# First expert layer: gate and up matrices loaded side by side in pieces of 2 MB, down matrices in a ring of their own

## The edit

The host lays the gate and the up matrix of each expert side by side, so that one load brings both: 2 MB, 16 KB in each partition, in one of six homes that are pairs of W's slots. The down matrices (1 MB, 8 KB in each partition, as before) go round six homes of their own, the four scratch places, "rows" and "features". The loads of a group are now its pairs, then its downs. A pair's home comes free when the up product that reads it is done, where a gate's slot came free with the gate product. TensorE waits for a group's pairs ahead of the gate product. The order of the loads known ahead becomes: shared pair, four pairs, four downs, shared down. "scratch3" has a further wait. The loads for experts whose tokens overflow (left out below) read the new array too; they are not used unless a count is over zero.

```diff
@@ -83,22 +83,36 @@
 
 SLOTS, SLOT_WORDS = 12, 2048
 
-PLACES1 = list(range(12)) + ["scratch2", "scratch0", "scratch1", "scratch3", "rows", "features"]
-PIECES1 = [(-1, kind, 0) for kind in range(3)] + [(g, kind, j) for g, group in enumerate(GROUPS1) for kind in range(3) for j in range(len(group))]
+PAIRS1 = list(range(6))
+SINGLES1 = ["scratch2", "scratch0", "scratch1", "scratch3", "rows", "features"]
 SHARED_BEHIND = 3
-KNOWN_AHEAD = [p for p in PIECES1 if p[0] < 0 or GROUPS1[p[0]][p[2]][0] < STATIC1]
-KNOWN_AHEAD = [p for p in KNOWN_AHEAD if p != (-1, 2, 0)] + [(-1, 2, 0)]
-LOADS1 = KNOWN_AHEAD + [p for p in PIECES1 if p not in KNOWN_AHEAD]
-READ1 = [p for p in PIECES1 if p != (-1, 2, 0)]
-READ1.insert(READ1.index((SHARED_BEHIND + 1, 0, 0)), (-1, 2, 0))
-RING = {}
-for i, piece in enumerate(LOADS1):
-    RING[piece] = PLACES1[i] if i < len(PLACES1) else RING[READ1[i - len(PLACES1)]]
-
-SETS1 = [(-1, kind) for kind in range(3)] + [(g, kind) for g in range(NG1) for kind in range(3)]
+
+
+def in_reading_order(kind):
+
+    pieces = [(g, kind, j) for g, group in enumerate(GROUPS1) for j in range(len(group))]
+    at = pieces.index((SHARED_BEHIND + 1, kind, 0)) if kind else 0
+    return pieces[:at] + [(-1, kind, 0)] + pieces[at:]
+
+
+def known_ahead(piece):
+
+    return piece[0] < 0 or GROUPS1[piece[0]][piece[2]][0] < STATIC1
+
+
+READ1 = {kind: in_reading_order(kind) for kind in (0, 2)}
+KNOWN_AHEAD = [(-1, 0, 0)] + [(g, kind, j) for kind in (0, 2) for g in range(2) for j in range(2)] + [(-1, 2, 0)]
+assert sorted(KNOWN_AHEAD) == sorted(p for kind in READ1 for p in READ1[kind] if known_ahead(p))
+LOADS1 = KNOWN_AHEAD + [(g, kind, j) for g in range(2, NG1) for kind in (0, 2) for j in range(len(GROUPS1[g]))]
+RING, BEFORE = {}, {}
+for kind, homes in ((0, PAIRS1), (2, SINGLES1)):
+    for i, piece in enumerate([p for p in LOADS1 if p[1] == kind]):
+        BEFORE[piece] = READ1[kind][i - 6] if i >= 6 else None
+        RING[piece] = homes[i] if i < 6 else RING[BEFORE[piece]]
+
+SETS1 = [(-1, 0), (-1, 2)] + [(g, kind) for g in range(NG1) for kind in (0, 2)]
 SET_SIZE = [1 if g < 0 else len(GROUPS1[g]) for g, _ in SETS1]
 LANDED1 = {m: sum(SET_SIZE[i] for i in range(n % 12, n + 1, 12)) for n, m in enumerate(SETS1)}
-assert min(sum(SET_SIZE[n:n + 12]) for n in range(len(SETS1) - 11)) > len(PLACES1)
 RING_USES = [sum(SET_SIZE[n::12]) for n in range(12)]
 
 
@@ -202,6 +216,8 @@
         "b_routers": np.concatenate([inputs[name][0] for name in ("b_router", "b_router_group_2", "b_router_expert_2")]),
         "ada_bias_first": ada_rows_of(FIRST_ADA, inputs, (0, 1)),
         "ada_bias_later": ada_rows_of(LATER_ADA, inputs, (0,)),
+        "we_gate_up": np.concatenate([inputs[name][0].reshape(E1, P, KD * F1) for name in ("we_gate", "we_up")], 2),
+        "ws_gate_up": np.concatenate([in_long_rows(inputs[name][0]) for name in ("ws_gate", "ws_up")], 1),
         "w_ada_first": np.stack([np.stack([in_long_rows(ada[s][:, h * 512:(h + 1) * 512]) for h in range(2)]) for s in first]),
         "w_ada": np.stack([in_long_rows(ada[s]) for s in range(len(first), 6)]),
         "w_ada_2": np.stack([in_long_rows(w) for w in ada2]),
@@ -478,12 +494,15 @@
         spare1 = {"scratch3": scr[:, NS - 4 * SLOT_WORDS:NS - 3 * SLOT_WORDS], "scratch0": scr[:, NS - 3 * SLOT_WORDS:NS - 2 * SLOT_WORDS], "scratch1": scr[:, NS - 2 * SLOT_WORDS:NS - SLOT_WORDS],
                   "scratch2": scr[:, NS - SLOT_WORDS:NS], "rows": xn[:].rearrange("p a b -> p (a b)"), "features": hT_words}
 
-        def slot_words(piece):
-            s = RING[piece]
-            return W[:, s * SLOT_WORDS:(s + 1) * SLOT_WORDS] if s in range(SLOTS) else spare1[s]
+        def pair_words(piece):
+            s = 2 * RING[piece] * SLOT_WORDS
+            return W[:, s:s + 2 * SLOT_WORDS]
 
         def piece_view(piece):
-            return slot_words(piece).rearrange("p (k n) -> p k n", k=F1 // P if piece[1] == 2 else KD)
+            g, kind, j = piece
+            if kind == 2:
+                return spare1[RING[piece]].rearrange("p (k n) -> p k n", k=F1 // P)
+            return pair_words((g, 0, j))[:, kind * SLOT_WORDS:(kind + 1) * SLOT_WORDS].rearrange("p (k n) -> p k n", k=KD)
         assert NS - 5 * SLOT_WORDS >= SPARE2, SPARE2
         afar = {6: scr[:, NS - 3 * SLOT_WORDS:NS - SLOT_WORDS], 7: scr[:, NS - 5 * SLOT_WORDS:NS - 3 * SLOT_WORDS],
                 8: scr[:, NS - SLOT_WORDS:NS + SLOT_WORDS], 9: hx[:, 0:2 * SLOT_WORDS]}
@@ -603,8 +622,8 @@
                 g, kind, _ = piece
                 if g < 0:
                     sp.wait_ge(*((S["sh_gateup"], NB), (S["sh_down"], 1))[kind // 2])
-                elif kind < 2:
-                    sp.wait_ge(S["e1_gateup"], 2 * g + kind + 1)
+                elif kind == 0:
+                    sp.wait_ge(S["e1_gateup"], 2 * g + 2)
                 else:
                     sp.wait_ge(S["e1_down"], g + 1)
 
@@ -612,12 +631,14 @@
 
                 g, kind, j = piece = LOADS1[i]
                 place = RING[piece]
-                if i >= len(PLACES1):
-                    consumed(READ1[i - len(PLACES1)])
+                if BEFORE[piece]:
+                    consumed(BEFORE[piece])
                 elif place in ("scratch0", "scratch1", "scratch2", "scratch3"):
                     sp.wait_ge(S["branch_in"], 4)
                     sp.wait_ge(S["ada_summed"], 7)
                     sp.wait_ge(S["stream_used"], AT["w_out"] + 1)
+                    if place == "scratch3":
+                        sp.wait_ge(S["gates_made"], 2)
                 elif place == "rows":
                     sp.wait_ge(S["hs_part"], 8)
                     sp.wait_ge(S["hs_left"], 8)
@@ -625,15 +646,17 @@
                     sp.wait_ge(S["sh_gateup"], NB)
                 else:
 
-                    sp.wait_ge(S["stream_used"], AT[("adb4", "adb5", "w_out")[place // 4]] + 1)
-                if g < 0:
-                    src = A[("ws_gate", "ws_up", "ws_down")[kind]][0]
-                    src = rows(src) if kind == 2 else long_rows(src, KD)
-                else:
+                    sp.wait_ge(S["stream_used"], AT[("adb4", "adb5", "w_out")[place // 2]] + 1)
+                loaded = S[f"ring{SETS1.index(piece[0:2]) % 12}"]
+                if g >= 0:
                     at = GROUPS1[g][j][0]
                     expert = at if at < STATIC1 else sp.value_load(order[0:1, at:at + 1], min_val=1, max_val=E1) - 1
-                    src = long_rows(A[("we_gate", "we_up", "we_down")[kind]][0, expert], F1 // P if kind == 2 else KD)
-                sp.dma_start(piece_view(piece), src).then_inc(S[f"ring{SETS1.index(piece[0:2]) % 12}"], 16)
+                if kind == 0:
+                    sp.dma_start(pair_words(piece), A["ws_gate_up"] if g < 0 else A["we_gate_up"][expert]).then_inc(loaded, 16)
+                elif g < 0:
+                    sp.dma_start(piece_view(piece), rows(A["ws_down"][0])).then_inc(loaded, 16)
+                else:
+                    sp.dma_start(piece_view(piece), long_rows(A["we_down"][0, expert], F1 // P)).then_inc(loaded, 16)
 
             for i in range(len(KNOWN_AHEAD)):
                 load_piece(i)
@@ -643,8 +666,8 @@
 
             def ring_free(slots):
 
-                for piece in READ1[-len(PLACES1):]:
-                    if RING[piece] in slots:
+                for piece in READ1[0][-len(PAIRS1):]:
+                    if not {2 * RING[piece], 2 * RING[piece] + 1}.isdisjoint(slots):
                         consumed(piece)
 
             def over_loads(L, names):
...
@@ -1563,6 +1590,7 @@
             routed(1, 0, wr, E1)
             def landed(g, kind):
 
+                kind = kind // 2 * 2
                 pe.wait_ge(S[f"ring{SETS1.index((g, kind)) % 12}"], 16 * LANDED1[g, kind])
 
             def shared_gateup(b, half):
@@ -1579,10 +1607,10 @@
                     for f in range(2):
                         last = tr(PS[7][:, f * T + b * P:f * T + (b + 1) * P], a_sh[:, b, f * P:(f + 1) * P], ident[:])
                 last.then_inc(S["sh_turned"], 1)
+                landed(-1, 2)
 
             def shared_down():
 
-                landed(SHARED_BEHIND, 2)
                 for b in range(NB):
                     for h in range(2):
                         for f in range(2):
@@ -1590,8 +1618,7 @@
                                       start=False, stop=False)
                 last.then_inc(S["sh_down"], 1)
 
-            for kind in range(2):
-                landed(-1, kind)
+            landed(-1, 0)
             pe.wait_ge(S["gates_made"], 2)
             shared_gateup(0, 0)
             loads()
```

More of the change, by code:

```diff
@@ L657, in item @@
                     sp.wait_ge(S["over_done"], n + L)
-                    for dst, name in zip(over_weights(L), names):
-                        sp.dma_start(dst, long_rows(A[name][0, expert], dst.shape[1])).then_inc(S[f"over_loaded{L}"], 16)
+                    for n, (dst, name) in enumerate(zip(over_weights(L), names)):
+                        if L == 1 and n < 2:
```

(8 more changed lines are left out.)

## The program it belongs to

```python
s = jax.nn.sigmoid((hf @ w_router).astype(jnp.float32))
_, idx = lax.top_k(s + b_router.astype(jnp.float32), TOP_K)
...
y = (jax.nn.silu(xb @ we_gate[e]) * (xb @ we_up[e])) @ we_down[e]
return acc.at[rows].add(y * rw[:, None].astype(y.dtype)), None
...
shared = (jax.nn.silu(hf @ ws_gate) * (hf @ ws_up)) @ ws_down
```

## Baseline

| | |
|---|---|
| median of 3 runs | 1427.29 us (1423.78 to 1428.4) |
| the profiled execution, its own time | 1424.04 us |
| span of its trace | 1422.3 us |
| mean granted TensorE clock | 0.92 |
| PE busy | 1176.9 us, 83% of the span |
| DMA | 507.81 MB, mean 357 GB/s |
| chain that ended last, by engine | PE 52%, DMA 26%, DMA queue of SyncE 10%, DVE 7% |
| DMA issues of `in_we_gate`, `in_we_up`, `in_we_down` to W | 1024 KB each, 23.6, 23.3, 24.2 us from issue to landing |

### Profiler output for the unedited kernel

How to read it: one execution, slowest core, us unless ns; L and a number is a source line. 1 busy time by engine, 2 the same in 40 slices (tenths; PEclk the granted TensorE clock), 3 DMA queues, 4 the chain that set the end, 5 groups by cost and what they waited for, 6 DMA issues and landing times.

```text
span 1422.3 us, 21079 instructions
## 1 busy us (share of the span) xinstructions
PE 1176.9 (83%) x8938; PEld 606.4 (43%) x8938; DVE 364.9 (26%) x941; ACT 181.8 (13%) x370; POOL 89.6 (6%) x118
## 2 busy tenths in 40 slices
PE   5999989999999999989987999898475564655647
PEld 3664435655555555545546554454121221212212
DVE  1598765521111111101103144333010000100002
ACT  1210112411111111111113012022000000000000
POOL 2499000000000000000000000000000000000000
PEclk9999999999999999999998999999777886877878
DMA  9965994789999999999993323939999999999995
GB/s 389 347 263 234 419 423 162 300 358 417 420 420 419 420 420 420 420 421 419 421 427 153 137 100 131 387 129 383 428 428 428 427 428 429 427 428 427 428 425 221
DMA packets 51802, 507.81 MB, mean 357 GB/s; under 512 B 6445, under 2 KB 7637, under 8 KB 11001
## 3 DMA queue, kind: packets, MB, share of 16 engines
q1 hardware_dynamic: 49689, 503.07, 84.9%
q10 hardware_dynamic: 2016, 3.36, 0.7%
HBM read 505.34 MB, written 1.06 MB: 356 GB/s over the span
## 4 chain that ended last, share of the span: by engine, by line
PE 52%; DMA 26%; SPq 10%; DVE 7%; issue 2%; ACT 1%; POOL 1%; DVEq 0%; POOLq 0%; ACTq 0%
SPq L636 8%; PE PS L1610 7%; DMA W<-in_w_expert_gate 6%; PE PS L1786 6%; DMA W<-in_w_expert_up 4%; PE PS L1679 4%; PE PS L1620 4%; PE PS L1471 3%; PE PS L1445 3%; PE PS L1800 3%; PE PS L1070 2%; DMA scr<-in_w_expert_up 2%; DMA W<-in_w_expert_down 2%; DMA hx<-in_w_expert_down 2%; DMA hx<-in_w_expert_up 2%
## 5 line engine op out<-in xcount | busy, mean ns | idle before, releaser
L1786 PE MATMUL PS<-W,scr 128*32 128x512 f32 x640 | 144.7, 723 | 85.5 <-DMA W<-in_w_expert_gate 20.6
L1786 PE MATMUL PS<-scr 128*32 128x512 f32 x288 | 110.3, 734 | 63.0 <-DMA W<-in_w_expert_gate 31.9
L2311 DVE TENSOR_TENSOR scr<-scr,PS 128x256 f32<-128x256 f32 (+1 forms) x33 | 23.4, 710 | 522.4 <-PE PS L1786 264.3
L1610 PE MATMUL PS<-W,scr 128*32 128x256 f32 (+1 forms) x1968 | 140.1, 387 | 9.9 <-DMA W<-in_we_up 8.4
L1471 PE MATMUL PS<-scr 128*128 128x512 f32 x248 | 114.7, 605 | 0.0
L1610 PEld LDWEIGHTS PS<-W,scr 128*32 128x32 f32 (+1 forms) x1968 | 79.4, 116 | 70.1 <-issue 14.9
L1786 PEld LDWEIGHTS PS<-W,scr 128*32 128x32 f32 x640 | 34.9, 130 | 148.2 <-issue 103.1
L1445 PE MATMUL PS<-scr 128*128 128x128 bf16 x1536 | 91.8, 220 | 0.0
L915 ACT COPY scr<-PS 128x512 f32<-128x512 f32 x66 | 38.6, 586 | 409.8 <-PE PS L1445 407.1
L1445 PEld LDWEIGHTS PS<-scr 128*128 128x128 bf16 x1536 | 89.3, 98 | 1.0 <-issue 0.6
L1800 PE MATMUL PS<-W,scr 128*32 128x512 f32 x288 | 65.7, 677 | 15.1 <-DMA scr<-in_w_expert_down 7.8
(11 more groups left out here) (430 smaller groups left out, 1460.8 us busy)
## 6 DMA issues: line engine op xcount, KB each, us to landing
W<-in_we_up SPq DMA_DIRECT2D x47, 1024.0 KB, 23.3
W<-in_we_gate SPq DMA_DIRECT2D x44, 1024.0 KB, 23.6
W<-in_w_ada SPq DMA_DIRECT2D x10, 4096.0 KB, 14.8
W<-in_w_expert_gate SPq DMA_DIRECT2D x20, 2048.0 KB, 29.9
W<-in_w_expert_up SPq DMA_DIRECT2D x20, 2048.0 KB, 29.7
W<-in_we_down SPq DMA_DIRECT2D x39, 1024.0 KB, 24.2
W<-in_w_expert_down SPq DMA_DIRECT2D x16, 2048.0 KB, 32.2
scr<-in_w_expert_gate SPq DMA_DIRECT2D x10, 2048.0 KB, 26.4
```

The lines of the kernel that those rows point to most:

```text
L1610: m = mm(PS[4 + kind][at:at + size, 0:F1], hTe[:, k, at:at + size], piece_view((g, kind, j))[:, k, :], start=(k == 0), stop=(k == KD - 1))
L1786: m = mm(PS[4 + kind][j * CAP2:(j + 1) * CAP2, :], hTe[:, k, j * CAP2:(j + 1) * CAP2], piece_view2((g, kind, j))[:, k, :], start=(k == 0), ...
L2311: v.tensor_tensor(av[:, 0:F].rearrange("s (c p) -> s p c", p=P), sg[:, 0:F].rearrange("s (p c) -> s p c", p=P), PS[5][:, 0:F].rearrange("s ...
```

## Measured

New time over old: 1.0097, so slower.

| | before | after |
|---|---|---|
| median, 4 runs each | 1425.53 us (1422.72 to 1428.4) | 1441.54 us (1437.04 to 1442.67) |
| ratio | | 1.0097, 95% interval 1.008 to 1.0113: slower, by about 1% |
| profiled execution, and its span | 1424.04 us, 1422.3 us | 1440.63 us, 1438.9 us |

The account below looks back on a forecast made before the run. The prediction took the DMA engines as the limit in the first expert layer, with the last landing and TensorE's work behind it setting the end. Terms: -6 + 5.5 + 1 + 3 = +3.5 us, giving 1430.5 us, range 1421 to 1440.

Parts of the forecast that it names:

- The start: Start of the first expert layer: empty last slots of W and homes released one product later lose capacity, 3 us counted.
- The rate: First expert layer's loads: two thirds of 201 MB move at 428 GB/s in place of 420, about 6 us less.
- The tail: Layer's end: down product starts about 5.5 us behind the last landing, plus 1 us counted for a lower granted clock.
- The strongest way to the other side: Idle stretches at the start absorb lost megabytes, early pairs hide part of the tail: about 1422 us; faster had chance 0.2.

## Review

### Why the direction was right and the size was not

**The main cause.** The change made the kernel 1% slower (1441.5 us against 1425.5, ratio 1.0097), mainly because it divides 18 homes that took any matrix into twelve slots for gates and ups and six for downs, behind one queue that issues in order. With that split and the order of loads that goes with it, every matrix still loaded by itself in 1 MB with 8 KB rows, the kernel took 1437.6 us against 1427.1. At the start of the layer, downs wait for the down product of one or two groups before, up to 15.2 us in one wait, while slots of W are free and the loads behind the waiting one can't pass it. By 350 us 49.4 MB have been moved since 180 us, and 55.8 before the change. From 350 us on the DMA engines have no gap, so the missing 6.4 MB, 15 us at 420 GB/s, are made good only as far as the rate is higher. The Trainium skill, "DMA: Bandwidth & Descriptors", section "Anatomy of one DMA — SWDGE (gpsimd) path", says that a semaphore wait happens on the issuing sequencer ahead of dispatch, and that the DMA engines only consume their queues; the trace agrees for these loads, which SyncE issues: the engines fall to a share of 0.34 while it waits.

**The start: the step that failed.** The prediction counted 3 us for it, from two causes: the last pair of W's slots empty from 220 to 270 us, and a home released one product later. Neither shows as a cause. The slots are not free while DMA is idle between 220 and 246 us: in both kernels they still hold a matrix of the earlier stage. Filling them with a fixed expert's pair as soon as they came free changed nothing (1442.9 us, 49.4 MB by 350 us as without). And the split without any pairing already loses 5.6 of the 6.4 MB; the 0.8 MB left for the later release are less than the 1 MB by which two traces with the same start differ. What the prediction passed over is that a free home of the other kind is no longer a home: it took 18 homes as 18 homes. It also did not see that the shared down matrix holds one of only six down homes until group 3. With that matrix read two groups earlier the changed kernel took 1438.3 us, 3.2 less; with the same shift in the kernel before as well, which made that one 3.1 us slower, the change cost 8.8 us and not 14 to 16. Mis-sized term: 3 us forecast, 15 us by the missing megabytes.

**The rate: right, a little smaller.** Forecast: 134 of 201 MB at 428 in place of 420 GB/s, 6 us. Measured: 424 GB/s from 350 to 725 us against 420, which over the 201 MB would be 4.5 us (an estimate), and loading each pair as two loads of 1 MB with 8 KB rows gave 420 again and the last pairs 5.7 us later. Row length and size of a load were changed together, so which of them gives the rate is open. How much of it the total keeps is less certain (medians 2.4 us apart).

**The tail: right.** Forecast: the down product starts 5.5 us behind the last landing, and 1 us for a lower clock. In the trace the last pairs land at about 739.2 us and the last down matrix, issued at 718.3, 28.9 us later at 747.2; the down product starts at 753.8, 6.6 us behind it. The gate product took 5.06 us behind a wait of 5.03 us, at a mean granted clock of 0.71, and 3.66 at full clock before. Moving 3.7 us of adding from behind the last pairs to the wait ahead of them took 5.7 us off the total (1435.8 us) and 5.1 off the stage.

**The sum.** Last landing: 736.9 before, 747.2 after, 10.2 later: 15 lost at the start less some 4 to 5 by the rate. With 6.6 of tail the down product starts 16.7 us later; 1.4 of that comes back, because it no longer runs behind a wait (5.03 us before), and the last adding starts 15.35 later. The signs of the prediction's terms were all right, but its sum was +3.5 us where +16.0 was measured, and 12 of the 12.5 us between them are the start. The time forecast, 1430.5 us, was 11 us too low; the measured median lies 1.5 us above the range. That the start cost anything was foreseen for causes that do not show, so the right sign of that term was luck.

The strongest way to the other side, that the idle stretches at the start absorb the lost megabytes, did not come true: in the kernel before the engines are idle there because the queue waits, 41 us for W's last slots and 15.8 us until the routing is known, and such idle time absorbs nothing.

### What to carry to other kernels

Count homes by what may go into them, not by their number: in a ring shared by all kinds a load waits for the oldest use, in split rings behind one in-order queue it waits for the slowest kind, and everything behind waits too. Look for it where the prefetch is still being built up, by adding up the megabytes issued and moved at a few times in both traces; what is missing when the transfers become gapless is the loss, as far as no higher rate makes it good. When loads are merged, count what TensorE has to do behind the last merged piece, and put work that does not need it in front of the wait.

### What was not expected of the hardware

The last gate product took 3.66 us behind a wait of 0.62 us, and 5.06, 5.98, 6.17 and 6.54 us behind waits of 5.03, 4.72, 6.22 and 6.47 us. The mean granted clock in the four long ones was 0.71, 0.60, 0.58 and 0.55; each began at 0.50, which is 1.2 of 2.4 GHz. So each of the four waits of 4.7 to 6.5 us cost 1.4 to 2.9 us more than itself. The length of the wait alone does not set this price: 4.72 us cost more than 5.03, and of two products of the same size one took 5.18 us behind a wait of 2.69 us (clock 0.70) and one 3.66 us behind 2.66 us (clock 1.00). In the kernel with the sixth pair filled early:

```profile
741.90 6.17 PE L1638 MATMUL PS<-W,scr 128*32 128x256 f32 x64 [6.22 <-DMA W<-in_we_gate_up]
```

The Trainium skill, "DMA: Bandwidth & Descriptors", section "Measured (HBM→SBUF, 128 partitions, SWDGE, issued from GpSimd)", gives 341 GB/s for a load of 1 MB and 425 for one of 16 MB. For SyncE's queue, kept full, the traces here show more for the small loads, and for these kernels they decide: 420 GB/s with loads of 1 MB, 424 where two thirds of the bytes come in loads of 2 MB, 428 with loads of 2 MB alone.
